# Attention inside a two-layer encoder: who multiplies the probabilities by the reciprocal row sums

## The chip, the cores and the metric

The program runs on 1 core of one Trainium2 chip. The metric is the device time in microseconds (us) of one execution. The engines are called as in the profile: PE (TensorE, with PEld for its weight loads), DVE (VectorE), ACT (ScalarE), POOL (GpSimd), SP (SyncE, which only issues DMAs).

## What is computed

The reference is a whole trunk: 528 tokens (16 meta tokens, then 512 frames) of width 1024 go through one state-space layer with a gated feed-forward block, and one layer of windowed attention with another feed-forward block. The change touches the attention's softmax alone:

```python
def sink_attend(q, k, v, bias, sink):
    s = jnp.einsum('bnqkgd,bnskd->bnkgqs', q.astype(f32), k.astype(f32)) * (HEAD_DIM ** -0.5)
    s = s + bias[None]
    sk = sink[None, None, :, :, None, None]
    m = jnp.maximum(jnp.max(s, axis=-1, keepdims=True), sk)
    p = jnp.exp(s - m)
    p = p / (jnp.sum(p, axis=-1, keepdims=True) + jnp.exp(sk - m))
    o = jnp.einsum('bnkgqs,bnskd->bnqkgd', p, v.astype(f32))
```

Frames attend in 8 chunks of 64 to their own chunk, the one before and the 16 meta tokens (144 keys); the meta tokens form a ninth block. There are 16 heads of size 64, and 4 heads of keys and values. Everything is float32.

## The kernel before

Each projection (gated unit, up, down, keys and values, queries, output) streams its weights. SP loads a slab of weights into `raw`, ACT copies it to a rounded high part `w_hi` (`split`, L570), POOL computes the rest `w_lo` = raw - w_hi (`low`, L1858), and PE multiplies high by high, high by low and low by high at L1102. Outside the start and attention, PE works on these products without a pause.

Attention (`attention()` on each engine) works on 8 pairs of heads, numbered hp = 0 to 7; the first two and the last two are written out, the middle four run in a loop. Two heads share one 128-partition tile, and the nine blocks of a pair are handled as three triples t = 0, 1, 2. The order of the work on each engine is written by hand, and is for one pair:

- PE (L1230 to L1283): the 9 score products (L1234), seven of eight parts of the next pair's query projection (L1102), the transposes of triples 0 and 1 (L1250, and L1251 for the meta keys), the eighth part of the projection, the transposes of triple 2, then the products with the values for triples 0, 1 and 2 (L1263, L1264). Transposes of a triple wait for the semaphore `p_ready`; the value products of a triple wait for `pt_copied`, those of triple 2 also for the next pair's queries.
- DVE (L1695 to L1732): for each triple `scores` adds the bias (L1701), takes the maximum (L1703) and negates it (L1704); `denominators` adds the sink's term to the row sums (L1710) and takes the reciprocal (L1711). The order is scores 0, scores 1, denominators 0, scores 2, denominators 1, denominators 2. Then it copies the transposed triples out of PSUM (L1726, L1727) for t = 0 and 1, scales the next pair's queries (`q_out`, L1689, L1692), copies triple 2, and subtracts the rounded part from the pair's output (L1730, L1731).
- ACT (L866 to L881): the exponentials of the three triples with their row sums (L874), then the high parts of two weight slabs (L570), then the rounded copy of the pair's output (L880, L881). A triple's exponentials wait for its maximum; the slabs don't wait for anything of this pair but the slab's DMA and its buffer.
- POOL (L1967 to L1976): for each triple it waits for the reciprocal (`rden_ready`), multiplies the 3x128 probabilities of the window (L1972) and the 3x16 of the meta keys (L1973), and signals `p_ready`; after the three triples it computes the low parts of the two slabs that ACT has split.

`link(ins)` makes the next instruction of the same engine wait for `ins` by a semaphore of its own; an instruction without it may begin while the one before is ending. `Chain.loop` and `per` count the links inside the loop.

Of the kernel before, what the change touches and what calls it, by code (L numbers as in the profile page):

```python
# [31 lines left out]
ALU = mybir.AluOpType  # L32
AX = mybir.AxisListType

P = 128
D = 1024
SEQ = 512
META = 16
# [19 lines left out]
BAND = 2 * CH  # L58
KEYS = BAND + META
# [17 lines left out]
GRP = 3  # L77
# [21 lines left out]
class Chain:  # L99
# [22 lines left out]
    def link(self, ins):  # L122

        self.did(ins)
        self.sync()
# [11 lines left out]
def trunk(nc, x, meta, s5_norm, s5_lambda_re, s5_lambda_im, s5_log_step, s5_b_re, s5_b_im, s5_c_re, s5_c_im,  # L137
# [152 lines left out]
    rden = tiles(zc.put("rden", 2 * NQ), 2)  # L290
# [12 lines left out]
    prob = za.put("prob", 2 * NQ * KEYS)[:].rearrange("p (b n j) -> p b n j", b=2, n=NQ)  # L303
    probm = za.put("probm", 2 * NQ * META)[:].rearrange("p (b n j) -> p b n j", b=2, n=NQ)
# [14 lines left out]
    with ctx:  # L319
# [46 lines left out]
        dint_set, dist_abs, dist_set, pads_zero = (sem(n) for n in ("dint_set", "dist_abs", "dist_set", "pads_zero"))  # L366
        kv_evicted, vt_full, v_copied, k_written, v_written, k_in, v_in = (
            sem(n) for n in ("kv_evicted", "vt_full", "v_copied", "k_written", "v_written", "k_in", "v_in"))
        xq_hi_done, xq_lo_done, q_evicted, scores_done, m_ready, exp_done, rden_ready, p_ready = (
            sem(n) for n in ("xq_hi_done", "xq_lo_done", "q_evicted", "scores_done", "m_ready", "exp_done",  # L370
                             "rden_ready", "p_ready"))
        pt_full, pt_copied, pv_done, ao_hi_done, ao_lo_done = (
            sem(n) for n in ("pt_full", "pt_copied", "pv_done", "ao_hi_done", "ao_lo_done"))

# [971 lines left out]
        def _(dve):  # L1346
# [3 lines left out]
            link = chain.link  # L1350
# [317 lines left out]
            def attention():  # L1668
# [26 lines left out]
                def heads(hp, e, ahead):  # L1695
                    def scores(t):

                        three = slice(GRP * t, GRP * (t + 1))
                        dve.wait_ge(scores_done, hp * GRP + (t + 1))
                        s = prob[:, e, three, :]  # L1700
                        link(stt(s, dist[:, three, :], column(negslope, hp),  # L1701
                                 bank[t][:, 0:GRP * KEYS].rearrange("p (n j) -> p n j", n=GRP), ALU.mult, ALU.add))
                        link(nc.vector.reduce_max(mneg[:, e, three], s, AX.X))  # L1703
                        ts(mneg[:, e, three], mneg[:, e, three], column(sink, hp), -1.0, ALU.max, ALU.mult  # L1704
                           ).then_inc(m_ready, 1)

                    def denominators(t):
                        three = slice(GRP * t, GRP * (t + 1))
                        dve.wait_ge(exp_done, hp * GRP + (t + 1))
                        link(tt(rden[:, e, three], den[:, e, three], esnk[:, e, three], ALU.add))  # L1710
                        nc.vector.reciprocal(rden[:, e, three], rden[:, e, three]).then_inc(rden_ready, 1)  # L1711

                    scores(0)
                    scores(1)
                    denominators(0)
                    scores(2)
                    denominators(1)
                    denominators(2)
                    for t in range(GRP):
                        if ahead and t == GRP - 1:  # L1720
                            q_out(hp + 1 if isinstance(hp, int) else dve.snap(hp + 1), 1 - e)
                        three = slice(GRP * t, GRP * (t + 1))
                        dve.wait_ge(pt_full, hp * GRP + (t + 1))
                        if t == 0 and (not isinstance(hp, int) or hp >= 1):
                            dve.wait_ge(pv_done, hp)
                        copy(pt[:, three, :], bank[t][:, 0:GRP * P].rearrange("p (n q) -> p n q", n=GRP))  # L1726
                        copy(ptm[0:GRP * META, t, :], bank[t][0:GRP * META, GRP * P:(GRP + 1) * P]  # L1727
                             ).then_inc(pt_copied, 1)
                    dve.wait_ge(ao_hi_done, hp + 1)
                    tt(tile_of(ao_lo, hp, META, L), slot[2][:, 1, :], f32(tile_of(ao_hi, hp, META, L)), ALU.subtract)  # L1730
                    tt(tile_of(ao_lo, hp, 0, META), slot[3][:, 0, 0:META], f32(tile_of(ao_hi, hp, 0, META)), ALU.subtract  # L1731
                       ).then_inc(ao_lo_done, 1)  # L1732
# [2 lines left out]
                q_out(0, 0)  # L1735
                heads(0, 0, True)
                heads(1, 1, True)
                per = 2 * (GRP * 3)
                with dve.Fori(1, KVH - 1) as j:
                    chain.loop(j, per)  # L1740
                    for e in range(2):
# [31 lines left out]
        def _(pool):  # L1773
            chain = Chain(pool, pool_chain)
            link = chain.link
# [172 lines left out]
            def attention():  # L1948
# [16 lines left out]
                low(S_Q + 3, 3, KC)  # L1965

                def heads(hp, e):  # L1967
                    for t in range(GRP):
                        three = slice(GRP * t, GRP * (t + 1))
                        pool.wait_ge(rden_ready, hp * GRP + (t + 1))  # L1970
                        s = prob[:, e, three, :]
                        tt(s[:, :, 0:BAND], s[:, :, 0:BAND], rden[:, e, three, None].to_broadcast([P, GRP, BAND]), ALU.mult)  # L1972
                        tt(probm[:, e, three, :], s[:, :, BAND:KEYS], rden[:, e, three, None].to_broadcast([P, GRP, META]),  # L1973
                           ALU.mult).then_inc(p_ready, 1)
                    for n in range(2):
                        low(hp * 2 + (S_Q + 4 + n), 2 * e + n, KC)  # L1976

# [49 lines left out]
```

## Time and profile before

| | us |
|---|---|
| median of 3 runs | 1279.81 |
| lowest and highest | 1278.87, 1279.87 |
| the profiled execution, its own time | 1279.92 |
| span of the profiled execution, first to last instruction | 1278.1 |
| PE busy in the span | 1150.8 (90%) |
| POOL busy | 640.3 (50%) |
| DVE busy | 531.3 (42%) |
| ACT busy | 502.9 (39%) |
| granted clock of TensorE, mean | 0.966 |

The span is what the trace shows; the execution's own time is 1.8 us more. PE is the busiest engine, and the chain of work that ended last runs through PE for 79% of the span. The other engines' busy shares are averages: in the feed-forward stages they wait for PE, in attention and at the start PE waits for them.

### The profile page before, as it was taken

How to read it: one execution, taken by the hardware profiler on the slowest of the kernel's cores; microseconds unless marked ns; L12 is line 12 of the kernel's file. 1: busy time of each engine (PE TensorE's matmuls, PEld its weight loads, DVE VectorE, ACT ScalarE, POOL GpSimd, SP SyncE). 2: the span in 40 equal slices, each digit the busy share in tenths (PEclk: the TensorE clock that was granted, in tenths of full speed). 3: DMA queues.
4: the chain of work that ended last, by engine and by line, in shares of the span. 5: the costliest groups of instructions: out<-in, count | busy, mean ns of one | idle time of the engine just before them, and what ended most of it. 6: DMA issues, size and time to landing. Idle time of an engine off the chain costs nothing.

```text
span 1278.1 us, 27250 instructions
## 1 busy us (share of the span) xinstructions
PE 1150.8 (90%) x9971; PEld 1119.5 (88%) x9971; DVE 531.3 (42%) x1011; ACT 502.9 (39%) x908; POOL 640.3 (50%) x534
## 2 busy tenths in 40 slices
PE   1265488998999999999999999999999999999996
PEld 1254366998999999999999988889999999999996
DVE  5678571103544444441111577744444444430111
ACT  3452144324444444442222455454544444442222
POOL 1441922555455555556554534365655555565551
PEclk9867798999999999999999999999999999999998
DMA  7000114332232333333332333322333333333321
GB/s 128 1 16 3 33 23 137 92 90 83 83 89 86 88 90 90 89 104 100 91 90 70 85 86 92 76 75 82 100 91 90 90 91 91 92 110 92 91 76 66
DMA packets 212467, 103.95 MB, mean 81 GB/s; under 512 B 37031, under 2 KB 210983, under 8 KB 212279
## 3 DMA queue, kind: packets, MB, share of 16 engines
q1 hardware_dynamic: 212325, 101.01, 28.5%
q10 hardware_dynamic: 84, 2.16, 0.8%
q8 instruction: 37, 0.61, 0.2%
q14 instruction: 21, 0.17, 0.0%
HBM read 97.60 MB, written 3.18 MB: 79 GB/s over the span
## 4 chain that ended last, share of the span: by engine, by line
PE 79%; DVE 5%; ACT 3%; POOL 2%; issue 2%; SPq 1%; ACTq 0%; DMA 0%; DVEq 0%; POOLq 0%
PE slot L1102 73%; PE slot L1028 1%; PE slot L1032 1%; ACT prob L874 1%; PE slot L1015 1%; DVE pt L1726 1%; SPq L452 1%; DVE qt L1689 1%; DVE mneg L1703 1%; DVE prob L1701 1%; PE slot L1001 0%; DVE ptm L1727 0%; PE slot L1263 0%; PE slot L1058 0%; PE slot L1045 0%
## 5 line engine op out<-in xcount | busy, mean ns | idle before, releaser
L1858 POOL TENSOR_TENSOR w_lo<-raw,w_hi 128x512 fp32r<-128x512 f32 (+2 forms) x312 | 430.1, 1381 | 424.0 <-ACT w_hi L570 399.9
L570 ACT ACTIVATE w_hi<-raw 128x512 fp32r<-128x512 f32 (+2 forms) x308 | 202.8, 662 | 403.8 <-PE slot L1102 400.9
L1102 PE MATMUL slot<-xa_hi,w_hi 128*128 128x264 f32 (+1 forms) x1728 | 351.3, 284 | 3.6 <-DVE xa_lo L1750 3.6
L1102 PE MATMUL slot<-xa_hi,w_lo 128*128 128x264 f32 (+1 forms) x1728 | 351.1, 285 | 0.0
L1102 PE MATMUL slot<-xa_lo,w_hi 128*128 128x264 f32 (+1 forms) x1728 | 351.1, 284 | 0.0
L1102 PEld LDWEIGHTS slot<-xa_hi,w_hi 128*128 128x128 f32 x1728 | 269.3, 189 | 4.0 <-issue 3.8
L1102 PEld LDWEIGHTS slot<-xa_lo,w_hi 128*128 128x128 f32 x1728 | 268.7, 189 | 0.0
L1102 PEld LDWEIGHTS slot<-xa_hi,w_lo 128*128 128x128 f32 x1728 | 268.2, 189 | 0.0
L1102 PE MATMUL slot<-act_hi,w_hi 128*128 128x264 f32 (+1 forms) x704 | 141.7, 282 | 0.0
L1102 PE MATMUL slot<-act_lo,w_hi 128*128 128x264 f32 (+1 forms) x704 | 141.5, 282 | 0.0
L1102 PE MATMUL slot<-act_hi,w_lo 128*128 128x264 f32 (+1 forms) x704 | 141.2, 282 | 0.0
L1637 DVE TENSOR_TENSOR slot<-slot,rinv 128x528 f32<-128x528 f32 (+1 forms) x88 | 62.4, 710 | 165.6 <-PE slot L1102 165.3
L1591 DVE TENSOR_TENSOR h<-slot,h 128x528 f32 (+5 forms) x24 | 16.8, 698 | 221.4 <-PE slot L1102 221.4
L1102 PEld LDWEIGHTS slot<-act_lo,w_hi 128*128 128x128 f32 x704 | 108.5, 188 | 0.0
L1102 PEld LDWEIGHTS slot<-act_hi,w_lo 128*128 128x128 f32 x704 | 108.3, 188 | 0.0
L1102 PEld LDWEIGHTS slot<-act_hi,w_hi 128*128 128x128 f32 x704 | 108.2, 188 | 0.0
L1640 DVE SCALAR_TENSOR_TENSOR cbuf<-slot,conv_w,cbuf 128x528 f32<-128x528 f32 (+1 forms) x88 | 66.9, 760 | 86.3 <-ACT cbuf L784 86.3
L1642 DVE SCALAR_TENSOR_TENSOR cbuf<-slot,conv_w,cbuf 128x528 f32<-128x528 f32 (+1 forms) x88 | 66.9, 760 | 12.7 <-DVE cbuf L1640 4.3
L784 ACT ACTIVATE cbuf<-slot,conv_w 128x528 f32<-128x528 f32 (+1 forms) x88 | 61.1, 694 | 22.7 <-DVE slot L1637 22.3
L1905 POOL TENSOR_TENSOR act_lo<-abuf,act_hi 128x528 f32 (+3 forms) x44 | 57.8, 1315 | 18.2 <-ACT act_hi L793 18.2
L789 ACT ACTIVATE slot<-cbuf 128x528 f32<-128x528 f32 (+1 forms) x44 | 26.8, 609 | 77.3 <-DVE cbuf L1642 77.3
L1867 POOL TENSOR_TENSOR acc<-acc,sq 128x528 f32<-128x528 f32 x32 | 45.5, 1421 | 17.9 <-ACT sq L734 17.9
(303 smaller groups left out, 1333.8 us busy)
## 6 DMA issues: line engine op xcount, KB each, us to landing
raw<-in_ffn_w_up SPq DMA_DIRECT2D x176, 256.0 KB, 2.9
raw<-in_ffn_w_down SPq DMA_DIRECT2D x32, 384.0 KB, 3.5
raw<-in_ffn_w_down SPq DMA_DIRECT2D x32, 320.0 KB, 3.3
raw<-in_s_w_glu SPq DMA_DIRECT2D x32, 256.0 KB, 2.7
raw<-in_w_q SPq DMA_DIRECT2D x16, 256.0 KB, 3.2
raw<-in_w_o SPq DMA_DIRECT2D x16, 256.0 KB, 3.0
xc<-in_x ACTq DMA_DIRECT2D x1, 2048.0 KB
xt<-in_x SPq DMA_DIRECT2D x1, 2048.0 KB, 9.2
```

What stands on the lines that cost most here:

```text
L452: dma(toep[t * HC:(t + 1) * HC, 16 * b:16 * (b + 1), t * HC:TH].rearrange("p (q g) c -> p q g c", g=2)[:, :, g2], kern[g2 * HC:(g2 + 1) * ...
L570: run(buffer_of(w_hi_all, buf, nk), buffer_of(raw_all, buf, nk), ACT.Copy).then_inc(hi_done, 1)
L784: run(cbuf[:, q, real:L], ubuf_of(q)[:, 2 + real:L + 2], ACT.Copy, scale=w).then_inc(tap_done[p], 1)
L789: run(ubuf_of(0)[:, 2 + real:L + 2], cbuf[:, 0, real:L], ACT.Silu).then_inc(silu_done[p], 1)
L1102: ins = mm(slot[dst][:, half, 0:b - a], w, xx[:, k, a:b], start=k == 0 and n == 0, stop=k == nk - 1 and n == 2)
L1591: tt(hm, product(e), hm, ALU.add).then_inc(h_done[p], 1)
L1637: tt(halves(ubuf_of(q)[:, 2 + live:L + 2]), (acc_of, live_of)[l](q), halves(rinv[:, live:L]), ALU.mult).then_inc(up_evicted[p], 1)
L1640: link(stt(cbuf[:, q, real:L], ubuf_of(q)[:, 1 + real:L + 1], w(q, 1), cbuf[:, q, real:L], ALU.mult, ALU.add))
L1642: ins = stt(cbuf[:, q, real:L], ubuf_of(q)[:, real:L], w(q, 0), cbuf[:, q, real:L], ALU.mult, ALU.add)
L1858: tt(buffer_of(w_lo_all, buf, nk), buffer_of(raw_all, buf, nk), f32(buffer_of(w_hi_all, buf, nk)), ALU.subtract).then_inc(lo_done, 1)
L1867: tt(acc[:, :], acc[:, :], sq[:, par, :], ALU.add).then_inc(acc_done[p], 1)
L1905: tt(tile_of(act_lo, m, real), abuf[:, real:L], f32(tile_of(act_hi, m, real)), ALU.subtract).then_inc(act_lo_done[p], 1)
```

## The change

The two products of a triple go from POOL to DVE, right behind the reciprocal and in the same order; DVE now signals `p_ready`. The reciprocal, which had been the last link before another engine, is now linked to the product behind it. The semaphore `rden_ready` is gone, and POOL's part of a pair is the two low parts alone.

```diff
--- before.py
+++ after.py
@@ -366,9 +366,9 @@
         dint_set, dist_abs, dist_set, pads_zero = (sem(n) for n in ("dint_set", "dist_abs", "dist_set", "pads_zero"))
         kv_evicted, vt_full, v_copied, k_written, v_written, k_in, v_in = (
             sem(n) for n in ("kv_evicted", "vt_full", "v_copied", "k_written", "v_written", "k_in", "v_in"))
-        xq_hi_done, xq_lo_done, q_evicted, scores_done, m_ready, exp_done, rden_ready, p_ready = (
+        xq_hi_done, xq_lo_done, q_evicted, scores_done, m_ready, exp_done, p_ready = (
             sem(n) for n in ("xq_hi_done", "xq_lo_done", "q_evicted", "scores_done", "m_ready", "exp_done",
-                             "rden_ready", "p_ready"))
+                             "p_ready"))
         pt_full, pt_copied, pv_done, ao_hi_done, ao_lo_done = (
             sem(n) for n in ("pt_full", "pt_copied", "pv_done", "ao_hi_done", "ao_lo_done"))
 
@@ -1708,7 +1708,11 @@
                         three = slice(GRP * t, GRP * (t + 1))
                         dve.wait_ge(exp_done, hp * GRP + (t + 1))
                         link(tt(rden[:, e, three], den[:, e, three], esnk[:, e, three], ALU.add))
-                        nc.vector.reciprocal(rden[:, e, three], rden[:, e, three]).then_inc(rden_ready, 1)
+                        link(nc.vector.reciprocal(rden[:, e, three], rden[:, e, three]))
+                        s = prob[:, e, three, :]
+                        tt(s[:, :, 0:BAND], s[:, :, 0:BAND], rden[:, e, three, None].to_broadcast([P, GRP, BAND]), ALU.mult)
+                        tt(probm[:, e, three, :], s[:, :, BAND:KEYS], rden[:, e, three, None].to_broadcast([P, GRP, META]),
+                           ALU.mult).then_inc(p_ready, 1)
 
                     scores(0)
                     scores(1)
@@ -1735,7 +1739,7 @@
                 q_out(0, 0)
                 heads(0, 0, True)
                 heads(1, 1, True)
-                per = 2 * (GRP * 3)
+                per = 2 * (GRP * 4)
                 with dve.Fori(1, KVH - 1) as j:
                     chain.loop(j, per)
                     for e in range(2):
@@ -1965,13 +1969,6 @@
                 low(S_Q + 3, 3, KC)
 
                 def heads(hp, e):
-                    for t in range(GRP):
-                        three = slice(GRP * t, GRP * (t + 1))
-                        pool.wait_ge(rden_ready, hp * GRP + (t + 1))
-                        s = prob[:, e, three, :]
-                        tt(s[:, :, 0:BAND], s[:, :, 0:BAND], rden[:, e, three, None].to_broadcast([P, GRP, BAND]), ALU.mult)
-                        tt(probm[:, e, three, :], s[:, :, BAND:KEYS], rden[:, e, three, None].to_broadcast([P, GRP, META]),
-                           ALU.mult).then_inc(p_ready, 1)
                     for n in range(2):
                         low(hp * 2 + (S_Q + 4 + n), 2 * e + n, KC)
```

On DVE, the piece from the third triple's scores to the first copy out of PSUM (pair 1, which is written out). Before:

```order
L1701 SCALAR_TENSOR_TENSOR prob<-dist,negslope,slot 128x432
L1703 TENSOR_REDUCE mneg<-prob 128x3
L1704 TENSOR_SCALAR mneg<-mneg,sink 128x3
L1710 TENSOR_TENSOR rden<-den,esnk 128x3
L1711 RECIPROCAL rden<-rden 128x3
L1710 TENSOR_TENSOR rden<-den,esnk 128x3
L1711 RECIPROCAL rden<-rden 128x3
L1726 COPY pt<-slot 128x384
```

With the change (the first copy out of PSUM, now L1730, follows on the last row):

```order
L1714 TENSOR_TENSOR probm<-prob,rden 128x48
L1701 SCALAR_TENSOR_TENSOR prob<-dist,negslope,slot 128x432
L1703 TENSOR_REDUCE mneg<-prob 128x3
L1704 TENSOR_SCALAR mneg<-mneg,sink 128x3
L1710 TENSOR_TENSOR rden<-den,esnk 128x3
L1711 RECIPROCAL rden<-rden 128x3
L1713 TENSOR_TENSOR prob<-prob,rden 128x3x128
L1714 TENSOR_TENSOR probm<-prob,rden 128x48
L1710 TENSOR_TENSOR rden<-den,esnk 128x3
L1711 RECIPROCAL rden<-rden 128x3
L1713 TENSOR_TENSOR prob<-prob,rden 128x3x128
L1714 TENSOR_TENSOR probm<-prob,rden 128x48
```

The products of triple 0 now stand ahead of the third triple's scores, and those of triples 1 and 2 ahead of the copies out of PSUM.

On POOL, the first pair of the loop. Before (the two products stand there three times, of which two are shown):

```order
L1972 TENSOR_TENSOR prob<-prob,rden 128x3x128
L1973 TENSOR_TENSOR probm<-prob,rden 128x48
L1970 REGISTER_ALU
L1972 TENSOR_TENSOR prob<-prob,rden 128x3x128
L1973 TENSOR_TENSOR probm<-prob,rden 128x48
L1857 ISA
L1858 TENSOR_TENSOR w_lo<-raw,w_hi 128x512
L1857 REGISTER_ALU
L1858 TENSOR_TENSOR w_lo<-raw,w_hi 128x512
```

With the change (the loop's body begins with the first of these rows):

```order
L1862 TENSOR_TENSOR w_lo<-raw,w_hi 128x512
L1861 REGISTER_ALU
L1862 TENSOR_TENSOR w_lo<-raw,w_hi 128x512
L1861 ISA
L1862 TENSOR_TENSOR w_lo<-raw,w_hi 128x512
```

The low parts no longer stand behind anything that waits for DVE. The instructions of PE, ACT and SP are the same.

## Rows read from the trace of the kernel before

**Rows 1.** The page's first part: busy us, share of the span, instructions.

```profile
PE 1150.8 (90%) x9971; PEld 1119.5 (88%) x9971; DVE 531.3 (42%) x1011; ACT 502.9 (39%) x908; POOL 640.3 (50%) x534
```

**Rows 2.** Busy time by stretch: attention, then output projection. Columns: PE, PEld, DVE, ACT, POOL, clock, DMA, GB/s.

```profile
735.10:841.50 106.40, 97.55 (x1163) 90.95 (x1162) 74.50 (x214) 52.65 (x204) 45.51 (x66) 1.00 0.33 80
841.50:888.50 47.00, 46.97 (x391) 47.00 (x392) 17.32 (x16) 20.96 (x32) 31.93 (x24) 1.00 0.32 92
```

**Rows 3.** The chain that ended last, pair 2: start us, us, what.

```profile
769.37 0.59 ACT prob L874 x3
770.28 0.39 DVE pt L1726
...
771.67 0.60 DVE qt L1689
...
773.16 0.56 DVE pt L1726
```

**Rows 4.** Timeline, pair 2, DVE: start us, us, instruction, [idle before it <-releaser].

```profile
766.56 0.16 DVE L1710 TENSOR_TENSOR rden<-den,esnk 128x3 f32<-128x3 f32 x1
766.76 0.18 DVE L1711 RECIPROCAL rden<-rden 128x3 f32<-128x3 f32 x1
766.86 0.67 DVE L1701 SCALAR_TENSOR_TENSOR prob<-dist,negslope,slot 128x432 f32<-128x432 f32 x1
...
769.99 0.16 DVE L1710 TENSOR_TENSOR rden<-den,esnk 128x3 f32<-128x3 f32 x1 [1.29 <-ACT prob L874]
770.19 0.18 DVE L1711 RECIPROCAL rden<-rden 128x3 f32<-128x3 f32 x1
770.28 0.54 DVE L1726 COPY pt<-slot 128x384 f32<-128x384 f32 x1
```

**Rows 5.** Timeline, pair 2, ACT: the last exponential's row sum, then two slabs.

```profile
769.77 0.19 ACT L874 ACTIVATION_READ_ACCUMULATOR prob<-prob,mneg 128x1 f32 x1
769.86 1.14 ACT L570 ACTIVATE w_hi<-raw 128x512 fp32r<-128x512 f32 x2
```

**Rows 6.** Timeline, pair 2, POOL: products of triple 2, then two low parts.

```profile
770.44 0.83 POOL L1972 TENSOR_TENSOR prob<-prob,rden 128x384 f32<-128x384 f32 x1 [0.61 <-DVE rden L1711]
771.23 0.27 POOL L1973 TENSOR_TENSOR probm<-prob,rden 128x48 f32<-128x48 f32 x1
771.46 2.50 POOL L1858 TENSOR_TENSOR w_lo<-raw,w_hi 128x512 fp32r<-128x512 f32 x2
```

**Rows 7.** DVE by line and shape: busy us, mean ns, idle before, releaser.

```profile
L1525 DVE TENSOR_TENSOR phase<-phase,slot 128x256 f32<-128x256 f32 x3 | 1.3, 422 | 0.1
...
L1378 DVE TENSOR_TENSOR bbar<-bbar,ltmp 128x512 f32<-128x512 f32 x1 | 0.7, 692 | 0.0
...
L1378 DVE TENSOR_TENSOR ph<-ph,ltmp 128x32 f32<-128x32 f32 x3 | 0.6, 191 | 0.1
```

**Rows 8.** Timeline at the kernel's start: DVE and POOL on SBUF data at once.

```profile
27.78 1.34 POOL L1794 TENSOR_TENSOR drow<-drow,dgain 32x512 f32<-32x512 f32 x1
...
27.93 1.34 DVE L1419 TENSOR_TENSOR pm_a<-pm_lbi,pm_li 32x128 f32<-32x128 f32 x1
...
29.20 0.27 DVE L1420 TENSOR_TENSOR pm_ci<-pm_lbi,pm_lr 32x128 f32<-32x128 f32 x1
29.20 1.40 POOL L1795 TENSOR_TENSOR dskip<-drow,diag 32x512 f32<-32x512 f32 x1
29.40 1.34 DVE L1421 TENSOR_TENSOR pm_b<-pm_n,pm_li 32x128 f32<-32x128 f32 x1
```

**Rows 9.** Timeline, pair 0, POOL: its first low part.

```profile
747.09 2.50 POOL L1858 TENSOR_TENSOR w_lo<-raw,w_hi 128x512 fp32r<-128x512 f32 x2 [1.55 <-ACT w_hi L570]
```

**Rows 10.** Timeline, pair 7, PE: transposes of triple 2, first value products.

```profile
837.04 0.55 PE L1250 MATMUL slot<-ident,prob 128*128 128x128 f32 x3 [1.01 <-POOL probm L1973]
...
837.62 0.34 PE L1263 MATMUL slot<-pt,vcur 128*64 128x64 f32 x4
```

**Rows 11.** Waits from 735 to 842 us: engine waited for, us, times, longest.

```profile
PE slot L1250 <- POOL probm L1973: 3.9, 11, 1.0
```

## The prediction

> **What bounds the kernel now.** The page's first part comes first: PE is busy for 90% of the span, DVE for 42% [rows 1], so an addition to DVE looks free. The busy time by stretch says where it is not. In the 106.4 us of attention PE works for 97.55 us; in the output projection behind it, for 46.97 of 47.0 us [rows 2]. PE never pauses there, so nothing that attention loses is regained later: a microsecond lost in attention is a microsecond at the end.
>
> Within attention the chain of waits is to be read next. In pair 2 it goes from ACT's last exponentials straight to DVE's copy of triple 0 (770.28), on to DVE's query scaling (771.67) and DVE's copy of triple 2 (773.16), after which PE makes the pair's last products [rows 3]. POOL's products are not on it. DVE works without a gap from the third triple's reciprocal to that copy, and the only hole inside its part of the softmax is the 1.29 us ahead of denominators 2, where it waits for ACT [rows 4]. So of three added product pairs, the one of triple 1 falls into a hole, those of triples 0 and 2 lie on the path.
>
> In what follows E is the end of a pair's last exponential, 769.77 + 0.19 = 769.96 us in pair 2 [rows 5]. DVE starts denominators 2 at E + 0.03, the reciprocal at E + 0.23 and the copies at E + 0.32 [rows 4].
>
> **What one triple's products cost DVE alone.** Three terms.
> - The link. Unlinked, an instruction starts 0.10 us behind the reciprocal's start (766.76 to 766.86); linked, the reciprocal starts 0.20 behind the addition (766.56 to 766.76) [rows 4]. The added link costs 0.10.
> - The product of 3x128. DVE has no 384-element product of SBUF data in this trace. Its nearest neighbours are 256 elements at 422 ns and 512 at 692 ns [rows 7]; I take the middle, 0.56 us, and keep both ends. The next instruction starts some 0.09 before its end, so 0.46 to 0.47 counts.
> - The product of 3x16: 32 elements take 191 ns [rows 7], so 48 take about 0.20, of which 0.11 to 0.12 counts.
>
> Together 0.68 us per triple. Triple 0's share delays scores 2, its exponentials and so E by 0.68. Triple 1's begins at once behind denominators 1 and would end 0.5 us before the delayed E: no cost, but that hole is its only cover. Triple 2's delays the copies by 0.68 to 0.69, to E + 1.01. Each pair then loses 1.37 us.
>
> Beside this the trace has an estimate from outside. The product takes POOL 0.83 us [rows 6] against my 0.56 for DVE, a ratio of 1.5. The Trainium skill (GPSIMD Engine Reference, Engine selection) sends such elementwise products to VectorE because GpSimd is about 2 times slower with two inputs. By that, 0.41 us would be the estimate, and the sum below 2 us less; no run here shows it, and I keep to the rows.
>
> **What meets on SBUF.** POOL now has only the low parts left, and their place matters. ACT starts the first of its two slabs at 769.86, two in 1.14 us [rows 5], so one ends after about 0.62, at E + 0.52. POOL's first low part begins 0.08 later at the latest (pair 0: 747.09), so at about E + 0.59. Before, it stood behind the products until 771.46, E + 1.50 [rows 6], when DVE was copying from PSUM. Now it begins in the middle of DVE's product of triple 2, which runs from E + 0.43 (reciprocal at E + 0.23 plus a linked step of 0.20) to E + 0.99. Both read two inputs in SBUF.
>
> What then happens is shown at the kernel's start [rows 8]. DVE's 32x128 product that starts 0.15 behind a POOL product takes 1.34 us where its neighbour takes 0.27; it ends 0.15 after POOL's end. Then DVE's 0.27 product and POOL's next start together, at 29.20: DVE's is not slowed, and DVE's next one, 29.40, takes 1.34 and ends at 30.74, 0.14 after POOL's end at 30.60. So one of the two works at a time, for a whole instruction, and POOL's waiting instruction goes ahead of DVE's next, even where DVE's are back to back. The Trainium skill (SBUF — State Buffer, section "SBUF: two separate sides") calls this an exclusive lock for the whole instruction between GpSimd and a VectorE instruction with two SBUF inputs; by that rule the trace agrees.
>
> Put into pair 2: DVE's 3x128 product holds the inputs until E + 0.99, POOL's low part then runs, and ends 1.13 us later (29.47 to 30.60 at the start, for a product of as many columns [rows 8]), at E + 2.12. DVE's small meta product waits for that and ends at about E + 2.18; the copies begin at E + 2.10 instead of E + 0.32. With the 0.68 of triple 0 the pair loses 1.78 + 0.68 = 2.46 us. Of this 1.09 is the collision. The second low part meets only copies and query scaling, which have an input in PSUM; POOL's low parts run beside them today, unharmed [rows 6].
>
> **The sum.**
> - Pair 0: its first low part started only at 747.09, after 1.55 us of waiting for a slab [rows 9]. POOL's products ended at 745.54, DVE's would at 745.54 + 0.68 - 0.45 = 745.8: no collision. 1.37.
> - Pairs 1 to 6: 6 x 2.46 = 14.8.
> - Pair 7 has no query scaling; its path goes through POOL's products, for which PE waits 1.01 us, and the first value products start 0.58 after the transposes [rows 10]. POOL's were ready at E + 1.54 (771.23 + 0.27 in pair 2 [rows 6]), so these products start at E + 2.17. Now they need DVE's first copies, E + 2.10 + 0.46 + 0.27 = E + 2.83, so E + 2.88. Loss 0.71 + 0.68 = 1.4.
>
> Total 17.5 us on the profiled execution's 1279.92: 1297.4. The median of the three runs is 1279.81, the same to 0.1, so I say 1297.3. With the product at 0.42 or 0.69 each term on the path moves by 0.135, 15 times: 1295.3 to 1299.3.
>
> Costed at nothing: POOL's 24 pairs of products that go (POOL is released 1 us earlier per pair and its results are needed a pair later, so this buys nothing), DMAs (none issued by these engines here; SP waits for the low parts, which end by about E + 3.4, before E + 4.0 as today (771.46 + 2.50) [rows 6]), and PE's granted clock, 1.00 through attention [rows 2]. PE's busy share there would fall from 92% to 79%. If the clock fell, the loss would be far more than forecast.
>
> **Rivals.**
> - **No collision**: the low part is late, or two short DVE instructions are not parted. Speaking for it, the rows with a collision are of 32 partitions and of other shapes. Pairs 0 to 6 lose 1.37 each, 9.6; in pair 7 the transposes come 0.45 earlier and the copies of triple 2 end later than before by little, together about 0.3. 1289.8. Chance 0.15.
> - **POOL first**: the low part starts before E + 0.43, ahead of DVE's product. Then the product waits for the first low part and the meta product for the second: about 1.1 us more in seven pairs, 1305. Against it, ACT's slab ends at E + 0.52. Chance 0.07.
> - **Faster**: DVE hands over sooner. From the reciprocal's start to both products done POOL's way takes 1.31 us (770.19 to 771.50 [rows 4, 6]), DVE's alone 0.86, and PE waits for POOL's result for 3.9 us in all [rows 11]. If DVE had slack ahead of its copies, these waits would shrink and up to 3.9 us go: 1276.0. It decides from the point where the copies' start has more slack than what the products add, 0.68 at the least. The chain of waits, which runs through these copies [rows 3], says it has none. Chance 0.03.
> - **No change**: a slack of just that size, for instance if DVE's time were made up by PE's waits. 1280. Chance 0.02.
>
> The forecast gets 0.73. A run can tell about 0.2% (2.6 us) from no change; the forecast and the first two rivals are all slower by more. Faster 0.03, same 0.02, slower 0.95. The range takes in the forecast's bounds and the rival without a collision, and leaves the other three out: 1289.0 to 1300.0.
>
> **What would show it.** On DVE: 24 products of 128x384 of about 0.56 us; the meta product about 0.2 us in triples 0 and 1, but about 1.3 us in triple 2 of seven pairs, and short in pair 0. On POOL: first low parts of about 1.5 us in those pairs, second ones of 1.27. Copies starting 2.1 us after ACT's last exponential. The stretch of attention longer by 17 to 18 us with PE's busy time unchanged, the stages behind it as long as before. It is wrong if the meta products are all short (then 1289.8), if the 3x128 product of triple 2 is the long one, if the granted clock in attention is under 1.00, or if the copies are no longer in the chain.

## The result, and the profile after

| | before | with the change |
|---|---|---|
| median, us | 1279.84 (4 runs beside the change's) | 1299.14 (4 runs) |
| lowest and highest, us | 1278.87, 1286.5 | 1299.0, 1302.88 |
| profiled execution, us | 1279.92 | 1299.0 |
| its span, us | 1278.1 | 1297.2 |
| attention, start of the L862 copy to start of the last meta subtraction of `ao_lo`, us | 106.1 | 125.2 |

The ratio is 1.0147, with a 95% interval of 1.0108 to 1.0185. The change costs 19 us. Forecast were 1297.3 us and a range of 1289.0 to 1300.0.

The first part of the page, of the changed kernel:

```profile
PE 1154.0 (89%) x9971; PEld 1121.8 (86%) x9971; DVE 554.2 (43%) x1059; ACT 502.9 (39%) x908; POOL 616.5 (48%) x486
```

DVE is busy for 22.9 us more and POOL for 23.8 less [rows 1]; the span grew by 19.1. Busy time includes the time in which an instruction that has begun is held up, and the shares hardly show the change. The busy times by stretch, with columns as in [rows 2], of the changed kernel; its attention first, then the first part of the output projection and the next stage:

```profile
735.10:860.30 125.20, 100.63 (x1162) 93.26 (x1162) 98.07 (x262) 52.63 (x204) 22.23 (x17) 0.97 0.28 69
860.30:907.00 46.70, 46.42 (x386) 46.45 (x387) 17.52 (x18) 20.95 (x32) 31.96 (x24) 1.00 0.32 90
907.00:1156.00 249.00, 249.00 (x2071) 248.87 (x2070) 112.71 (x151) 110.98 (x175) 138.85 (x108) 1.00 0.32 92
```

PE again hardly pauses behind attention (46.42 of 46.70 us, then 249.00 of 249.00). All 19.1 us of added span lie in attention, where PE works 100.63 us against 97.55 [rows 2]; its granted clock there is 0.97, not 1.00. The section on the prediction comes back to the clock.

The DVE, POOL and ACT timelines of pair 2, in the form of [rows 4 to 6], show the pair's end:

```profile
774.44 0.16 DVE L1710 TENSOR_TENSOR rden<-den,esnk 128x3 f32<-128x3 f32 x1 [0.57 <-ACT prob L874]
774.64 0.18 DVE L1711 RECIPROCAL rden<-rden 128x3 f32<-128x3 f32 x1
774.85 0.56 DVE L1713 TENSOR_TENSOR prob<-prob,rden 128x384 f32<-128x384 f32 x1
775.33 1.26 DVE L1714 TENSOR_TENSOR probm<-prob,rden 128x48 f32<-128x48 f32 x1
776.52 0.54 DVE L1730 COPY pt<-slot 128x384 f32<-128x384 f32 x1
...
775.01 2.75 POOL L1862 TENSOR_TENSOR w_lo<-raw,w_hi 128x512 fp32r<-128x512 f32 x2 [12.69 <-ACT w_hi L570]
...
774.22 0.19 ACT L874 ACTIVATION_READ_ACCUMULATOR prob<-prob,mneg 128x1 f32 x1
774.32 1.14 ACT L570 ACTIVATE w_hi<-raw 128x512 fp32r<-128x512 f32 x2
```

E is 774.22 + 0.19 = 774.41. The wide product of triple 2 starts at E + 0.44. POOL's first low part starts inside it, at E + 0.60. The meta product, an eighth as wide, takes 1.26 us, and the copy starts at E + 2.11, where it had started at E + 0.32. POOL's two low parts take 2.75 us together instead of 2.50 [rows 6], 0.25 more in front of the first. The hole ahead of denominators 2 has shrunk from 1.29 us [rows 4] to 0.57: triple 1's products are in it.

All instructions of the two new lines (duration minimum, median, maximum in ns, then first and last start):

```profile
L1713 DVE TENSOR_TENSOR prob<-prob,rden x24: 557/558/560, 741.0 to 853.0; 128x384 f32<-128x384 f32 x24
L1714 DVE TENSOR_TENSOR probm<-prob,rden x24: 199/202/1269, 741.5 to 853.4; 128x48 f32<-128x48 f32 x24
```

The wide product never varies. The meta product is short in triples 0 and 1 and in all of pair 0, and long in triple 2 of pairs 1 to 7. In the chain of waits it is now a piece of its own, between the exponentials and the copy (start, us, what):

```profile
775.33 1.26 DVE probm L1714
776.59 0.47 DVE pt L1730
...
777.92 0.60 DVE qt L1689
```

and in the list of waits of the attention stretch (total us, times, longest) PE waits for it where it had waited 3.9 us for POOL [rows 11]:

```profile
PE slot L1250 <- DVE probm L1714: 13.8, 15, 2.1
```

### The profile page after: what moved, and what is told of

It reads as the page before. It is cut to its first block, busy times and chain, and to the rows that moved or that the text cites. A ratio compares the mean times of both kernels' runs of the same rounds, so it can differ in the third digit from the quotient of the medians.

```text
span 1297.2 us, 27250 instructions
## 1 busy us (share of the span) xinstructions
PE 1154.0 (89%) x9971; PEld 1121.8 (86%) x9971; DVE 554.2 (43%) x1059; ACT 502.9 (39%) x908; POOL 616.5 (48%) x486
## 4 chain that ended last, share of the span: by engine, by line
PE 78%; DVE 6%; ACT 3%; issue 2%; POOL 2%; SPq 1%; ACTq 0%; DVEq 0%; DMA 0%; POOLq 0%
PE slot L1102 72%; ACT prob L874 1%; PE slot L1028 1%; PE slot L1032 1%; DVE probm L1714 1%; PE slot L1015 1%; DVE mneg L1703 1%; SPq L452 1%; DVE prob L1701 1%; DVE pt L1730 1%; DVE qt L1689 1%; PE slot L1263 0%; PE slot L1001 0%; PE slot L1264 0%; PE slot L1058 0%
```

## Experiments

Each kernel ran on one chip beside the kernel before. "Attention" is the stretch of the table above in the profiled execution. It leaves out the stages ahead of attention, whose end lies between 732.8 and 738.9 us in the profiled executions of these kernels, so it separates smaller differences than the total does; it is one execution each, read to 0.1 us. "Pair period" is the distance between the first query scalings (`q_out`) of two pairs.

### POOL's low parts wait until the products are done

The change, plus one wait on POOL:

```diff
                 def heads(hp, e):
+                    pool.wait_ge(p_ready, hp * GRP + GRP)
                     for n in range(2):
                         low(hp * 2 + (S_Q + 4 + n), 2 * e + n, KC)
```

> The changed kernel, but POOL's two low parts of a pair wait until DVE has signalled the products of triple 2. Collision theory: the meta product of triple 2 takes 0.20 us in all eight pairs (1.27 us in seven of them before), the first low part 1.27 us, and 7 x 1.09 = 7.6 us of the 1299.1 us go, with the 1.5 us that the two falls of the granted clock seem to have cost: 1290.0 to 1291.5 us. Rival, that the long meta product is DVE's own affair (its small slices, the full queue, the link): it stays at 1.27 us and the time at 1299.

Measured: 1290.07 us (1288.2 to 1293.38), ratio 1.0082 (1.0055 to 1.0109); attention 116.4 us, 10.3 more than before and 8.7 less than with the change. DVE and POOL in pair 1:

```profile
760.24 0.56 DVE L1713 TENSOR_TENSOR prob<-prob,rden 128x384 f32<-128x384 f32 x1
760.71 0.20 DVE L1714 TENSOR_TENSOR probm<-prob,rden 128x48 f32<-128x48 f32 x1
760.83 0.55 DVE L1730 COPY pt<-slot 128x384 f32<-128x384 f32 x1
...
760.99 2.50 POOL L1862 TENSOR_TENSOR w_lo<-raw,w_hi 128x512 fp32r<-128x512 f32 x2 [9.97 <-DVE probm L1714]
```

A wait added to POOL makes the kernel faster than the change by 9 us. Both sides are short again, and what remains is the products' own time in DVE's queue. The pair periods (from pair 0 on) are 14.26, 14.36, 14.61, 14.73, 14.60 against 15.34, 15.44, 15.68, 15.81, 15.68 with the change: the collision costs 1.08 us per pair.

### The short product first

The meta product ahead of the wide one, for every triple:

```diff
-                        tt(s[:, :, 0:BAND], s[:, :, 0:BAND], rden[:, e, three, None].to_broadcast([P, GRP, BAND]), ALU.mult)
                         tt(probm[:, e, three, :], s[:, :, BAND:KEYS], rden[:, e, three, None].to_broadcast([P, GRP, META]),
-                           ALU.mult).then_inc(p_ready, 1)
+                           ALU.mult)
+                        tt(s[:, :, 0:BAND], s[:, :, 0:BAND], rden[:, e, three, None].to_broadcast([P, GRP, BAND]), ALU.mult
+                           ).then_inc(p_ready, 1)
```

> The changed kernel with the two products of a triple in the other order: the 3x16 meta product first, the 3x128 one second, and nothing waits more than before. Collision theory: POOL's first low part arrives at about 0.59 us after the last exponential, when the 3x128 product has just begun (0.54); it waits, and behind that product DVE has only copies out of PSUM, so nothing of DVE is held up: both products short in all pairs, the first low part about 1.7 us, 1290.0 to 1291.5 us as with the wait. If POOL is a little earlier than the 3x128 product, that product takes about 1.6 us in seven pairs and the time stays at 1299. Rival of DVE's own affair: whichever stands second is lengthened by 1.07 us, 1299.

Measured: 1291.96 us (1291.29 to 1293.57), ratio 1.0097 (1.0077 to 1.0118); attention 116.5 us, the same as with the added wait to 0.1. Pair 2:

```profile
775.76 0.21 DVE L1713 TENSOR_TENSOR probm<-prob,rden 128x48 f32<-128x48 f32 x1
775.89 0.55 DVE L1715 TENSOR_TENSOR prob<-prob,rden 128x384 f32<-128x384 f32 x1
776.36 0.55 DVE L1731 COPY pt<-slot 128x384 f32<-128x384 f32 x1
...
775.92 2.88 POOL L1863 TENSOR_TENSOR w_lo<-raw,w_hi 128x512 fp32r<-128x512 f32 x2 [11.49 <-ACT w_hi L570]
```

POOL's low part starts 0.03 us behind DVE's wide product and waits for all of it: 2.88 us for two instead of 2.50. The wide product is the last of DVE's instructions with two inputs in SBUF, so nothing of DVE's is left behind POOL. Two orders of the same two instructions differ by 8.7 us of attention, and nobody waits for what POOL loses.

### One triple at a time

Only the named triple's products on DVE, the others on POOL as before, with a semaphore each for `transposes`:

```diff
+ON_DVE = (2,)
...
+                        if t in ON_POOL:
+                            ins.then_inc(rden_ready, 1)
+                            return
+                        link(ins)
```

Triple 2 alone:

> Only the products of triple 2 on DVE, those of triples 0 and 1 on POOL as before. Collision theory: pair 0 loses 0.69, pairs 1 to 6 lose 1.78 each (0.69 of DVE's own work, 1.09 of the collision), pair 7 loses 0.71: 12.1 us on 1279.8, 1291.9 us, with the meta product of triple 2 long in seven pairs. Rival, that DVE has slack ahead of its copies and the loss comes from triple 0 and its delayed scores: about 1281.

Measured: 1291.31 us (1290.22 to 1295.58), ratio 1.0088 (1.0068 to 1.0107); attention 118.0, 11.9 more than before. The eight meta products on DVE, seven of them long:

```profile
L1721 DVE TENSOR_TENSOR probm<-prob,rden x8: 199/1276/1279, 748.6 to 851.2; 128x48 f32<-128x48 f32 x8
```

Triple 1 alone:

> Only the products of triple 1 on DVE, those of triples 0 and 2 on POOL as before. Theory of the place: they fall into DVE's wait for the last exponentials (1.29 us before, 0.3 to 0.6 after), so the time is that of before, 1279.8 us, to within 0.5. Rival, that a product pair costs its 0.68 us wherever it stands, because DVE is the bound in attention: 1279.8 + 8 x 0.68 = 1285.3 us.

Measured: 1279.48 us (1277.56 to 1285.89, 12 runs) against 1281.79 for the kernel before beside it, ratio 0.9989 (0.9969 to 1.0009); attention 106.0, 0.1 less. No change.

Triple 0 alone:

> Only the products of triple 0 on DVE, those of triples 1 and 2 on POOL as before. Theory of the place: they stand ahead of the third triple's scores with no wait around them and delay everything behind, 8 x 0.68 = 5.4 us: 1285.2 us, no collision with a low part (those stand behind POOL's products of triple 2 again). Rival, that POOL's hand-over is what counts: triple 0 and its transposes come earlier, 1279 to 1280 us.

Measured: 1285.2 us (1282.81 to 1291.31, 12 runs) against 1281.79, ratio 1.0034 (1.0017 to 1.005); attention 111.5, 5.4 more. That the median is the expected 1285.2 to the digit is chance, since the kernel before was 2 us slower beside it than the 1279.8 reckoned with; the ratio stands for 2.2 to 6.4 us, and the 5.4 us lie inside.

The three parts add to 11.9 - 0.1 + 5.4 = 17.2 us of attention, where all together give 19.1. Of the 1.9 between them 1.2 lie in the last pair, where the granted clock fell (below). The other 0.7 lie ahead of it, 0.5 of them in the six pair periods; what makes them was not tried.

### More short pieces behind the wide product

The meta product of triple 2 as two of 3x8:

```diff
-                        tt(probm[:, e, three, :], s[:, :, BAND:KEYS], rden[:, e, three, None].to_broadcast([P, GRP, META]),
-                           ALU.mult).then_inc(p_ready, 1)
+                        cut = META // 2 if t == 2 else META
+                        for a, b in ((0, cut), (cut, META))[:1 + (t == 2)]:
+                            ins = tt(probm[:, e, three, a:b], s[:, :, BAND + a:BAND + b],
+                                     rden[:, e, three, None].to_broadcast([P, GRP, b - a]), ALU.mult)
+                        ins.then_inc(p_ready, 1)
```

> The changed kernel with the meta product of triple 2 cut into two instructions of 3x8 elements. Collision theory: the two engines take turns, so the first half waits for the first low part and the second half for the second low part: each about 1.2 to 1.3 us in seven pairs, the time longer by 7 x 1.27 + 0.1 = 9.0 us: 1308. Rival of a single delay that belongs to the first small product: one more short instruction per pair, 8 x 0.1 = 0.8 us: 1300.

Measured: 1300.11 us (1298.03 to 1301.94), ratio 1.0154 (1.0133 to 1.0174); attention 124.5. This missed the expected 1308. Pair 2, the two pieces in one row, then POOL's two low parts in one row and the second of them by itself:

```profile
779.06 1.33 DVE L1716 TENSOR_TENSOR probm<-prob,rden 128x24 f32<-128x24 f32 x2
780.32 0.54 DVE L1733 COPY pt<-slot 128x384 f32<-128x384 f32 x1
...
778.74 2.79 POOL L1865 TENSOR_TENSOR w_lo<-raw,w_hi 128x512 fp32r<-128x512 f32 x2 [12.72 <-ACT w_hi L570]
780.22 1.30 POOL L1865 TENSOR_TENSOR w_lo<-raw,w_hi 128x512 fp32r<-128x512 f32 x1
```

The second piece by itself:

```profile
780.22 0.17 DVE L1716 TENSOR_TENSOR probm<-prob,rden 128x24 f32<-128x24 f32 x1
```

Both pieces together take 1.33 us: there is one wait for one low part. The second piece begins together with POOL's second low part (780.22) and goes through; it is the low part that takes 1.30 us instead of 1.27. So the forecast's sentence that POOL's waiting instruction goes ahead of DVE's next "even where DVE's are back to back" is too strong.

### A longer piece behind the wide product

The wide product of triple 2 as two of 3x64, then the meta product:

```diff
-                        tt(s[:, :, 0:BAND], s[:, :, 0:BAND], rden[:, e, three, None].to_broadcast([P, GRP, BAND]), ALU.mult)
+                        cut = CH if t == 2 else BAND
+                        for a, b in ((0, cut), (cut, BAND))[:1 + (t == 2)]:
+                            tt(s[:, :, a:b], s[:, :, a:b], rden[:, e, three, None].to_broadcast([P, GRP, b - a]), ALU.mult)
```

> The changed kernel with the 3x128 product of triple 2 cut into two of 3x64 elements, the meta product behind them. With e6 the second short product was not held up by POOL's second low part; open is whether the engines take turns at all. If they do, once the instruction between the two low parts is long enough for POOL to come to its next one: the first low part falls ahead of the second half, the second low part ahead of the meta product, both long (1.2 to 1.3 us) in seven pairs, 7 x 1.2 us more than the changed kernel, 1307 to 1309 us. If DVE's instruction that is ready behind its own goes first: one long instruction per pair, and 8 x 0.1 + 7 x 0.15 = 1.9 us for the extra instruction and the later place of the gap: 1301 us.

Measured: 1310.33 us (1308.58 to 1311.38), ratio 1.0235 (1.0209 to 1.0261); attention 134.4, 28.3 more than before and 9.2 more than with the change. Pair 2:

```profile
776.45 1.70 DVE L1715 TENSOR_TENSOR prob<-prob,rden 128x192 f32<-128x192 f32 x2
778.07 1.26 DVE L1716 TENSOR_TENSOR probm<-prob,rden 128x48 f32<-128x48 f32 x1
779.25 0.54 DVE L1732 COPY pt<-slot 128x384 f32<-128x384 f32 x1
...
776.61 2.66 POOL L1864 TENSOR_TENSOR w_lo<-raw,w_hi 128x512 fp32r<-128x512 f32 x2 [13.91 <-ACT w_hi L570]
777.89 1.37 POOL L1864 TENSOR_TENSOR w_lo<-raw,w_hi 128x512 fp32r<-128x512 f32 x1
```

Here the two engines do alternate: first half, low part, second half, low part, meta product. Cutting one instruction in two, with the same arithmetic, costs 9 us more. Not all of it is turn-taking: the six periods add 7.6 us against the change, the last pair 1.6, and the mean granted clock of attention is 0.91 here against 0.97. In this kernel and in the one before it the instruction that began first goes next. The delayed half product ends at 776.72 + 1.42 = 778.14; POOL's second low part began at 777.89, the meta product only at 778.07, and the meta product waits. The delayed 3x8 piece was through at once, and its successor began no later than the low part. Starts stand in this order in all seven pairs of both kernels (a lead of POOL of 0.17 us here; a tie to 0.01 us there).

### Is the DVE queue the only bound?

The forecast had put every cost into DVE's queue, so something taken out of it should come back. The kernel before, with triple 1's copy out of PSUM done by ACT, behind its two slabs:

```diff
                     for n in range(2):
                         split_at(S_Q, j, 4 + 2 * par + n, KC)
+                    act.wait_ge(pt_full, hp * GRP + 2)
...
+                    run(pt[:, GRP:2 * GRP, :], slot[1][:, 1, 0:GRP * P].rearrange("p (n q) -> p n q", n=GRP), ACT.Copy)
+                    run(ptm[0:GRP * META, 1, :], slot[1][0:GRP * META, 1, GRP * P:(GRP + 1) * P], ACT.Copy
+                        ).then_inc(pt_act, 1)
```

> The kernel before, with the copy of triple 1 out of PSUM (both its instructions, 0.66 us of DVE's path) given to ACT, which is idle there. Theory that DVE's queue sets attention's time: DVE's query scaling moves ahead until it waits for PE's last part of the projection (0.3 us earlier than now), 7 x 0.3 = 2.1 us less than before: 1277.7 us. Rival, that PE or ACT is as late as DVE: 1279.8 us or more.

Measured: 1280.32 us (1277.1 to 1283.27, 12 runs) against 1281.14, ratio 1.0 (0.9986 to 1.0013); attention 105.3, 0.8 less. The pair periods say why it is not more: the second to the fifth are 12.67, 12.83, 12.86, 12.84 against 12.96, 13.19, 13.20, 13.20 before, but the first is 13.88 against 12.82. ACT in pair 0:

```profile
744.26 0.63 ACT L570 ACTIVATE w_hi<-raw 128x512 fp32r<-128x512 f32 x1 [2.61 <-DMA raw<-in_w_q]
745.14 0.63 ACT L570 ACTIVATE w_hi<-raw 128x512 fp32r<-128x512 f32 x1 [0.26 <-DMA raw<-in_w_q]
745.68 0.47 ACT L882 ACTIVATE pt<-slot 128x384 f32<-128x384 f32 x1
```

The copy stands behind slabs that wait for a DMA. I had costed ACT's place in the queue at nothing.

The same copy taken out of the kernel with the short product first:

> e2 (all products on DVE, the meta product first) with the same copy given to ACT. Theory that DVE's queue sets the time: here the projection's last part is done long before DVE comes to it, so the whole 0.66 us counts in seven pairs, 4.6 us less than e2 in the same session, about 1286 to 1287 us. Rival, that PE's waits are the bound in e2: no change against e2, 1291 to 1292 us.

Measured: 1288.4 us (1286.84 to 1293.41, 5 runs), ratio 1.0068 (1.0042 to 1.0094); attention 115.5, 0.9 less than without the copy on ACT, not 4.6. That is one execution, of 1292.32 us, 3.9 above the median of the five. By the two ratios the gain over the kernel without the copy on ACT is 3.7 us, with intervals that overlap, so whether the expected 4.6 us are there stays open. Its pair periods are 15.87, 13.71, 15.05, 14.57, 13.88, 13.79 against 14.26, 14.38, 14.61, 14.73, 14.61, 14.52. Three pairs gain 0.67 to 0.73, as expected. Pair 0 loses 1.6: PE waits there for ACT's copy, which stands behind the slabs again.

```profile
752.22 0.44 PE L1272 MATMUL slot<-pt,vcur 128*64 128x64 f32 x4 [1.76 <-ACT ptm L883]
```

There (750 to 758 us) and at 794 to 798 us the granted clock is 0.79, 0.78 and 0.66.

The copy ahead of the slabs, in the kernel before:

```diff
+                    act.wait_ge(pt_full, hp * GRP + 2)
...
+                    run(pt[:, GRP:2 * GRP, :], slot[1][:, 1, 0:GRP * P].rearrange("p (n q) -> p n q", n=GRP), ACT.Copy)
...
                     for n in range(2):
                         split_at(S_Q, j, 4 + 2 * par + n, KC)
```

> The kernel before with triple 1's copy out of PSUM done by ACT, now ahead of ACT's two weight slabs instead of behind them. In the run with the copy behind the slabs the six steady pairs took 12.83 us each where before they took 13.20, but pair 0 took 1.06 us more, because ACT's copy stood behind a slab that waited 2.61 us for its DMA. If that is the whole account, the copy in front keeps the 0.36 us per pair and loses nothing in pair 0: 7 x 0.36 = 2.5 us off the attention stretch, 103.6 us instead of 106.1, 1277.3 against 1279.8, a ratio near 0.998. The rival: the slabs now start 0.7 us later, POOL's low parts with them, and what frees the slab's buffer for SP's next DMA comes later, so that a wait for a DMA comes in a later pair: no gain or a loss of 1 us per such wait.

Measured: 1277.15 us (1275.91 to 1285.25, 12 runs) against 1279.45, ratio 0.9984 (0.9965 to 1.0002); attention 103.9, 2.2 less, with a first period of 12.53 and the next at 12.67 and 12.84. The loss in pair 0 is gone. PE in pair 2 shows what bounds it now:

```profile
769.56 0.55 PE L1256 MATMUL slot<-ident,prob 128*128 128x128 f32 x3 [0.28 <-POOL probm L1985]
```

From these transposes (E + 1.59, E = 767.97 here) to the next pair's scores PE has no wait that the view lists: the bound is POOL's products of triple 2.

In addition the meta product of triple 2 on DVE, beside POOL's wide one:

```diff
+                        if t == 2:
+                            pe.wait_ge(pm_dve, hp + 1)
...
+                        dve.wait_ge(rden_ready, hp * GRP + GRP)
+                        tt(probm[:, e, three, :], prob[:, e, three, BAND:KEYS],
+                           rden[:, e, three, None].to_broadcast([P, GRP, META]), ALU.mult).then_inc(pm_dve, 1)
```

> The kernel before with triple 1's copy done by ACT ahead of its slabs (the run before this one: attention 103.9 us against 106.1), and in addition the meta product of triple 2 alone done by DVE (3x16, right behind the reciprocal), while POOL does the 3x128 product of triple 2. Theory: with triple 1's copy off DVE the end of a pair is set by POOL's two products of triple 2, then PE's transposes of triple 2 and its value products without a pause. Without the meta product POOL is done 0.2 to 0.27 us earlier, the transposes start at E+1.40 instead of E+1.60, and each of 8 pairs gains about 0.2: another 1.6 us, attention 102.3, about 1275.6, a ratio near 0.997. DVE's meta product starts 0.06 us before POOL's product and should be short (0.20), POOL's product behind it late by about 0.1. Rival A: DVE's copies, later by 0.23, set the end again: nothing gained over the run before. Rival B: POOL's 3x128 gets in first and the DVE product waits 0.8 us for it: copies at E+1.4 and a loss of about 0.5 us per pair.

Measured: 1279.5 us (1275.06 to 1282.76, 12 runs) against 1280.56, ratio 0.9982 (0.9964 to 1.0); attention 103.8. Pair 2:

```profile
772.77 0.21 DVE L1728 TENSOR_TENSOR probm<-prob,rden 128x48 f32<-128x48 f32 x1
...
772.81 0.85 POOL L1992 TENSOR_TENSOR prob<-prob,rden 128x384 f32<-128x384 f32 x1 [0.60 <-DVE rden L1723]
...
773.72 0.55 PE L1258 MATMUL slot<-ident,prob 128*128 128x128 f32 x3
...
776.05 0.34 PE L1274 MATMUL slot<-pt,vcur 128*64 128x64 f32 x4
```

The transposes start at E + 1.39 (E = 772.33), 0.2 earlier, as meant. But the first value product of triple 2 then starts 0.41 behind the row before it (775.64), against 0.21 at the same place without this step (771.48 to 771.69), since the copy of triple 2 ends at 775.72 + 0.27 = 775.99; the next scores start at 776.83, E + 4.50, exactly as without this step (772.47 against E = 767.97). That is rival A. DVE, POOL and PE are within 0.2 us of each other here, so no single move gains much. Neither of these two kernels beats the one before by more than the intervals allow; the 2.2 us by which attention is shorter are seen in one profiled execution each.

## Why the prediction was right, and where it was off

**Which engine sets the end: right.** The chain of waits ran through DVE's copies, and the three runs with one triple each confirm the assignment: triple 1 free (-0.1 us), triple 0 on the path (5.4), triple 2 on the path and into the collision (11.9). The rivals "faster" and "no change" needed slack ahead of the copies, and there was none. The last four experiments narrow this: DVE's lead as the bound is only about 0.36 us per pair, so the account by DVE's queue alone holds for work added to it, not for work removed.

**The product: right, the step around it a little small.** The 128x384 product takes 558 ns against an estimated 0.56 us. The neighbour of 256 elements [rows 7] reads one input from PSUM (`slot`) and the one of 512 does not, so the middle was taken between unlike rows, and its coming out to 0.002 us is in part luck. On the path a triple costs a little more than the predicted 0.68: reciprocal to wide product 0.21, to the meta product 0.48, to the copy 0.12, less the 0.10 of before, 0.71. In the run without a collision the pairs are longer by 1.44 us in the mean (14.26 against 12.82 and so on), not 1.37. Over 15 terms that is 0.5 us. With triple 0 alone on DVE the six periods are longer by 0.68 each, as predicted; the excess shows only with several triples there. The outside estimate of 0.41 us falls: POOL's 0.83 us [rows 6] is 1.5 times 0.558. The Trainium skill (GPSIMD Engine Reference, Engine selection) says about 2 times for elementwise work with two inputs; the trace disagrees for this shape, and moving the work costs DVE more than the page would make one think.

**The collision: right.** Predicted were 1.09 us per pair, copies at E + 2.10, a long meta product in seven pairs and none in pair 0; measured 1.08, E + 2.11, seven and none. The rival without a collision is what the first two experiments produce on purpose: 1290.07 and 1291.96 against its 1289.8. The Trainium skill (SBUF — State Buffer, section "SBUF: two separate sides") speaks of an exclusive lock held for the whole instruction; the trace agrees, 1.26 us for a 0.20 us product that met a low part. The same sentence of the skill gives the pair to whichever starts first, which fits the two runs with a product in two. My own sentence, that POOL's waiting instruction goes ahead of DVE's next, was too strong, as the run with two 3x8 pieces showed. That only one of DVE's instructions with two inputs in SBUF followed here, so that the number was not touched, is luck.

**The clock: wrong, and the largest term that I missed.** The prediction costed PE's granted clock at nothing, 1.00 throughout, and named a clock under 1.00 in attention as a sign of being wrong; it was 0.97, and PE's busy time, which was to stay, rose by 3.1 us. It also said that a fall would make the loss far more than forecast, and that was not so either: of two falls one cost nothing. Four-us stretches of the changed kernel (columns as above, the clock third from the end):

```profile
820.00:824.00 4.00, 2.06 (x16) 1.57 (x15) 3.29 (x10) 2.53 (x9) 1.82 (x2) 0.95 0.16 24
824.00:828.00 4.00, 4.00 (x69) 3.54 (x71) 3.28 (x10) 0.00 (x0) 0.93 (x1) 0.62 0.00 0
...
852.00:856.00 4.00, 1.90 (x12) 1.23 (x14) 3.39 (x9) 1.55 (x6) 2.89 (x3) 0.79 0.01 3
856.00:860.00 4.00, 2.92 (x68) 2.78 (x66) 1.02 (x4) 1.04 (x3) 0.34 (x1) 0.78 0.48 133
```

Means of 0.62 and 0.78 are stretches spent partly at the lower of the two levels, 1.2 GHz instead of 2.4. PE was busy for only 2.06 and 1.90 of the 4 us around the fall, waiting for DVE's products. The first fall leaves its pair period at 15.68 us, the same as that of the pair period two before it. The second meets the end of the last pair. Its transposes, its first value product and ACT's output copy:

```profile
854.76 0.90 PE L1250 MATMUL slot<-ident,prob 128*128 128x128 f32 x3 [2.07 <-DVE probm L1714]
...
855.80 0.49 PE L1263 MATMUL slot<-pt,vcur 128*64 128x64 f32 x4
...
858.96 0.60 ACT L880 ACTIVATE ao_hi<-slot 128x512 fp32r<-128x512 f32 x1 [5.41 <-PE slot L1264]
```

The same place in the run with two 3x8 pieces, which has the collision too but a granted clock of 1.00 there (855 to 863 us):

```profile
858.91 0.55 PE L1250 MATMUL slot<-ident,prob 128*128 128x128 f32 x3 [2.14 <-DVE probm L1716]
...
859.66 0.34 PE L1263 MATMUL slot<-pt,vcur 128*64 128x64 f32 x4
...
861.92 0.60 ACT L880 ACTIVATE ao_hi<-slot 128x512 fp32r<-128x512 f32 x1 [4.28 <-PE slot L1264]
```

The transposes start at E + 2.24 (E = 852.52), close behind the meta product that the sum had ending at E + 2.18. From them to ACT's copy it takes 4.20 us with the change and 3.01 without the fall: the clock costs 1.19 us. Without it the first value products start 0.75 us behind the transposes, against 0.58 before [rows 10], since they wait for DVE's first copies; that is the wait that the sum had at E + 2.83.

**The sum.** Up to pair 0's query scaling (735.12 to 747.07 against 735.14 to 745.82) 1.3 us were lost, against 1.37. The six periods behind it add 15.1, against 14.8. The last pair adds 2.7, against 1.4; 1.2 of that is the clock. So 19.1 against 17.5: the miss of 1.6 us is the clock in the last pair, 0.3 us of DVE's steps and 0.1 of rest. The measured 1299.14 us are just inside the range, whose upper end of 1300.0 came from a product of 0.69 us that was not there; it was the width kept for that term that held the clock's 1.2 us, and that is luck.

That the clock falls because PE waits longer was not tried by itself. It fell with the change twice and in the run with two 3x8 pieces once (0.57 at 796 to 800 us), where PE waits for a product for up to 2.1 us, and most often with the wide product in two, where it waits for up to 3.2 us (the mean of 735 to 812 us was 0.93). It stayed at 1.00 in the added wait's run, in the one with the short product first (longest such wait 1.0 us) and in the one with triple 2 alone (1.7). In the run with the short product first and the copy on ACT it fell at PE's wait of 1.76 us for ACT's copy, and once more at one of 1.45 us for a product. But with the change the stretch from 836 to 840 us, where PE was busy for 2.14 us, stayed at 1.00. What exactly sets a fall off stays open.

## What to carry to other kernels

Before elementwise work is moved onto an engine that looks half idle, find that engine's place in the chain of waits: 24 product pairs that kept POOL busy for 26 us of its own, off the path, cost 19 us of span on DVE, and the same pairs cost nothing where they fell into a hole of DVE's queue. A moved instruction also moves its neighbours: POOL's next work started 0.9 us earlier and met DVE on the inputs in SBUF. Where VectorE and GpSimd have to meet, let the short instruction go first and the long one last, or hold GpSimd back with a wait; either gave back 9 of the 19 us here, where nothing waits for what GpSimd loses by it.

## What the runs showed that was not expected

- Of DVE and POOL the instruction that had begun first went next, whatever its length: a second piece of 3x8 that began together with POOL's low part went through at once (1.33 us for both pieces), a 3x16 product that began 0.17 us behind one waited for it (1.26 us).
- The low parts of POOL, 2.50 us for two alone, took 2.75, 2.88, 2.79 and 2.66 us in the kernels that met, and none of that was on the path.
- The granted clock fell to 0.62 in a 4 us stretch in which PE itself was busy for all 4.00 us, just behind one in which it was busy for 2.06; in the kernel with the wide product in two it was 0.57 at 848 to 852 us. In the kernel before it was 1.00 through attention [rows 2], with PE busy for 92% of the stretch; with the change that share is 80%.
